# Eight modulation units summed on VectorE by output features

## The diff under test

Units 6 and 7 go from TensorE in attention 0 to VectorE in the feed-forward's down part, with both lanes; units 8 and 9 go from there to projection 1, which now holds four units, two chunks in each of its steps 1 to 8. All summed units are laid out with output features on the partitions: a chunk is 2 x 128 outputs by 1024 contraction elements, and one `tensor_tensor_reduce` multiplies it by silu(c), broadcast to all partitions as a row, and sums along the row straight into the column of `MODC`. The reductions, row copies and row turns of these units are gone. The broadcast rows come by DMA from GpSimd's queue (`CROWS`, `CROWL`), and ScalarE takes their Silu.

```diff
-MOD_PRE, MOD_ATT0, MOD_ATT = 2, 4, 4
-SUMMED = (2, 3, 8, 9, 10, 11)
+MOD_PRE, MOD_ATT0, MOD_ATT = 2, 4, 2
+SUMMED = (2, 3, 6, 7, 8, 9, 10, 11)
...
-        MSUM0 = sb("MSUM0", [P, 2, D], F32, R0 + 66 * K)
-        MSUM1 = sb("MSUM1", [P, 2, D], F32, 32 * K)
-        MSUM2 = sb("MSUM2", [P, 2, D], F32, R0 + 60 * K)
-        ROWS0 = sb("ROWS0", [P, 2, 2, P], F32, R0 + 80 * K)
-        ROWS1 = sb("ROWS1", [P, 2, P], F32, R0 + 56 * K)
+        CROWS = sb("CROWS", [P, 2, D], F32, R0 + 66 * K)
+        CROWL = [sb(f"CROWL{s}", [P, D], F32, at) for s, at in enumerate((R0 + 60 * K, 32 * K))]
+        WASTEL = [sb(f"WASTEL{t}", [P, D], F32, at * K) for t, at in enumerate((36, 40))]
+        WASTE = [sb(f"WASTE{t}", [P, D], F32, R0 + at * K) for t, at in enumerate((74, 58))]
...
-        def mod_sum(u, lane):
-
-            if u < MOD_ATT0:
-                return MSUM0[:, lane, :]
-            return (MSUM1 if u < 10 else MSUM2)[:, u % 2, :]
+        def mod_rows_before(u):
+
+            return sum(n not in SUMMED for n in range(u))
 
         def mod_lanes(u):
 
-            return range(2 if u < MOD_ATT0 else 1)
+            return range(2 if u < 8 else 1)
 
         def summed_at(part, step):
 
             steps = {"in": {i: [4 * 2 + i - 1] for i in range(1, 9)},
-                     "down": {1: [32], 2: [33], 3: [34, 35], 4: [36, 37], 5: [38, 39]},
-                     "in1": {3: [40], 4: [41], 5: [42], 6: [43], 7: [44], 8: [45], 9: [46, 47]}}
+                     "down": {i: [24 + i - 1] for i in range(1, 9)},
+                     "in1": {i: [32 + 2 * (i - 1), 33 + 2 * (i - 1)] for i in range(1, 9)}}
...
             gp.wait_ge(s_modused, MQ * MOD_PRE)
+            gp.dma_start(CROWS[:, :, :].rearrange("p s d -> p (s d)"),
+                         vecs[96:112].rearrange("r q -> (r q)").partition_broadcast(P)).then_inc(s_crow, 16)
             rows = ZP[:, 0:ZL]
...
+                if p == 2:
+                    gp.wait_ge(s_mul, FT)
+                    for s in range(2):
+                        gp.dma_start(CROWL[s][:, :], vecs[96 + 8 * s:104 + 8 * s].rearrange("r q -> (r q)")
+                                     .partition_broadcast(P)).then_inc(s_crow, 16)
...
+                if m == MQ * MOD_ATT0:
+                    pe.wait_ge(s_modused, m)
...
-            def mod_reduce(u):
-
-                bank, at = mod_place(u)
-                pe.wait_ge(s_modsum, SUMMED.index(u) + 1)
-                pe.wait_ge(s_modrow, u)
-                for lane in mod_lanes(u):
-                    one = CN[:, C_ONE + lane * LANE:C_ONE + (lane + 1) * LANE]
-                    for j in range(4):
-                        last = mm(PS[j * LANE:(j + 1) * LANE, bank, at:at + 256], one,
-                                  mod_sum(u, lane)[:, j * 256:(j + 1) * 256],
-                                  start=lane == 0, stop=lane == len(mod_lanes(u)) - 1)
-                last.then_inc(s_modred, 1)
 
...
-                    pe.wait_ge(s_modrow, 10)
-                    pe.wait_ge(s_modc, 10)
+                    pe.wait_ge(s_fold, 2)
...
-                    if c == 4:
-                        mod_reduce(2)
-                    if c == 6:
-                        mod_columns(2)
-                    if c == C_IN1 + 7:
-                        mod_reduce(10)
...
-                mod_reduce(3)
...
-                    if i == DU + 2:
-                        pe.wait_ge(s_yread, y_read[1] + 3)
-                        mod_reduce(8)
-                    if i == DU + 3:
-                        mod_columns(8)
-                    if i == DU + 4:
-                        mod_reduce(9)
...
+                    if c == 0:
+                        act.wait_ge(s_crow, 16)
+                        fn(CROWS[:, :, :], CROWS[:, :, :], ACT.Silu).then_inc(s_csilu, 1)
...
                     gate_out(1, 0)
                     gate_out(1, 1)
+                    act.wait_ge(s_crow, 48)
+                    for s in range(2):
+                        fn(CROWL[s][:, :], CROWL[s][:, :], ACT.Silu).then_inc(s_csilu, 1)
...
 
                 for m in summed_at(part, step):
                     u, q = divmod(m, MQ)
-                    w = raw("mod", m).rearrange("p (k n) -> p k n", k=2)
+                    l, seg = divmod(u, 6)
+                    w = raw("mod", m).rearrange("p (t k) -> p t k", t=2)
+                    lanes = len(mod_lanes(u))
+                    rows = [CROWS[:, 0, :], CROWS[:, 1, :]] if u < MOD_ATT0 else [r[:, :] for r in CROWL]
+                    waste = WASTE if u < MOD_ATT0 else WASTEL
                     if q == 0:
-                        dve.wait_ge(s_silu, 2)
-                        if u < MOD_ATT0:
-                            dve.wait_ge(s_modred, SUMMED.index(u))
-                        elif u < 10:
-                            dve.wait_ge(s_prod, NPROD)
+                        dve.wait_ge(s_csilu, 1 if u < MOD_ATT0 else 3)
+                    if m == MQ * (MOD_ATT0 + MOD_ATT):
+                        dve.wait_ge(s_prod, NPROD)
+                    dve.wait_ge(s_modused, m)
                     dve.wait_ge(*landed("mod", m))
-                    for k in range(2):
-                        for lane in mod_lanes(u):
-                            acc, s = mod_sum(u, lane), ST[:, 2 * q + k, lane:lane + 1]
-                            if (q, k) == (0, 0):
-                                last = v.tensor_scalar(acc, w[:, k, :], s, None, ALU.mult)
-                            else:
-                                last = v.scalar_tensor_tensor(acc, w[:, k, :], s, acc, ALU.mult, ALU.add)
-                            if (k, lane) != (1, mod_lanes(u)[-1]):
-                                link(last)
+                    for t in range(2):
+                        for lane in range(lanes):
+                            last = v.tensor_tensor_reduce(out=w[:, t, :] if lane == lanes - 1 else waste[t][:, :], in0=w[:, t, :],
+                                                          in1=rows[lane], scale=1.0, scalar=0.0, op0=ALU.mult,
+                                                          op1=ALU.add,
+                                                          accum_out=MODC[:, l, 8 * seg + 2 * q + t, lane:lane + 1])
                     last.then_inc(s_modused, 1)
-                    dve.wait_ge(s_modused, m + 1)
                     if q == MQ - 1:
-                        v.memset(SM[:, 220:221], 0.0).then_inc(s_modsum, 1)
+                        dve.wait_ge(s_modused, m + 1)
+                        cols = MODC[:, l, 8 * seg:8 * seg + 8, 0:lanes]
+                        bias = VT[:, 48 * l + 8 * seg:48 * l + 8 * seg + 8].unsqueeze(2).to_broadcast([P, 8, lanes])
+                        v.tensor_tensor(cols, cols, bias, ALU.add).then_inc(s_modc, 1)
...
-                fold(0, 3, 0)
-                fold(1, 0, 1).then_inc(s_fold, 1)
+                fold(0, 3, 0).then_inc(s_fold, 1)
...
                 mod_products("down", i)
+                if i == 9:
+                    dve.wait_ge(s_modc, 8)
+                    fold(1, 0, 1).then_inc(s_fold, 1)
...
-    w = w.reshape(DEPTH, MQ, 2, P, 6, 2, 4, P)
-    first = w[0, :, :, :, 0:2].swapaxes(3, 4)
-    units = np.concatenate([first, w[0, :, :, :, 2:6], w[1]], axis=3)
-    return np.ascontiguousarray(units.transpose(3, 0, 2, 1, 5, 4, 6)).reshape(MOD_UNITS, MQ, P, CW)
+    by_rows = w.reshape(DEPTH, MQ, 2, P, 6, 2, 4, P)
+    first = by_rows[0, :, :, :, 0:2].swapaxes(3, 4)
+    units = np.concatenate([first, by_rows[0, :, :, :, 2:6], by_rows[1]], axis=3)
+    units = np.ascontiguousarray(units.transpose(3, 0, 2, 1, 5, 4, 6)).reshape(MOD_UNITS, MQ, P, CW)
+    for u in SUMMED:
+        l, seg = divmod(u, 6)
+        by_columns = w.reshape(DEPTH, D, 6, D)[l, :, seg, :].T.reshape(MQ, 2, P, D)
+        units[u] = by_columns.swapaxes(1, 2).reshape(MQ, P, CW)
+    return units
```

More of the change, by code:

```diff
@@ L67 @@
 C_ID, C_MA, C_MB, C_COS, C_SIN, C_IOTA = 0, 128, 640, 704, 960, 1216
-C_ONE, LANES_ONE = 1224, 64
-C_ALL = C_ONE + LANES_ONE
+C_ALL = 1224
 NS = 3
@@ L108, in shape_constants @@
     cn[:, C_IOTA:C_IOTA + 8] = np.arange(8, dtype=np.float32)
-    for lane in range(2):
-        cn[:, C_ONE + lane * LANE + lane] = 1.0
     return cn
@@ L367, in mod_row @@
                 return ROWS_PRE[:, u, 0:256].rearrange("p (h q) -> p h q", h=2)
-            if u < MOD_ATT0:
-                return ROWS0[:, u % 2, :, :]
-            if u >= 10:
-                return ROWS1[:, :, :]
             return ROWS_AT[:, 4 + u % 2 * 2:6 + u % 2 * 2, TOK - P:TOK]
@@ L377, in mod_place @@
                 return 6 + u, 0
-            return (4 if u in (8, 9) else 7), 0
+            return 7, 0
         def column_place(u):
@@ L498, in trunk @@
         s_silu = sem("silu_c_ready")
-        s_modsum = sem("mod_products_summed")
-        s_modred = sem("mod_sums_in_psum")
+        s_crow = sem("c_rows_landed")
+        s_csilu = sem("silu_c_rows_ready")
         s_modrow = sem("mod_row_copied")
@@ L1074, in mod_columns @@
```

(46 more changed lines are left out.)

## The computation

```python
def trunk_sketch(x, c, ctx, c_ctx, p):          # cut from the reference
    for l in range(2):
        m  = silu(c)     @ w_mod[l] + b_mod[l]  # 6 x 1024: shift, scale, gate, twice
        mc = silu(c_ctx) @ w_mod[l] + b_mod[l]
        h  = x * (1 + scale) + shift
        x  = layernorm(alpha * x + gate * mixer(h))      # projection, attention, output projection
        h  = x * (1 + scale2) + shift2
        x  = layernorm(alpha * x + gate2 * ffn_or_moe(h))
```

## Baseline

| | before |
|---|---|
| median of 3 runs | 1709.61 us (1708.64 to 1710.76) |
| profiled execution | 1707.02 us, span 1704.6 us |
| TensorE (PE) busy | 1605.0 us, 94% |
| VectorE (DVE) busy | 954.5 us, 56% |
| ScalarE (ACT) busy | 653.2 us, 38% |
| attention 0, 200 to 225 us | PE 25.00, DVE 20.37, ACT 19.46 of 25 us |
| projection 1, 680 to 700 us | PE 17.70, DVE 19.59, ACT 7.01 of 20 us |
| projection 1, 700 to 720 us | PE 20.00, DVE 19.58, ACT 6.01 of 20 us |

### Its profile

The page is one execution under the profiler, slowest core; times in us unless marked ns, Lnnn a source line. Parts: engine busy times, 40 slices in busy tenths (PEclk is TensorE's granted clock), DMA queues, the critical chain, the costliest instruction groups (busy, mean ns, idle before and its releaser), DMA issues.

```text
span 1704.6 us, 27651 instructions
## 1 busy us (share of the span) xinstructions
PE 1605.0 (94%) x11164; PEld 1199.4 (70%) x11164; DVE 954.5 (56%) x1366; ACT 653.2 (38%) x958; POOL 28.7 (2%) x49
## 2 busy tenths in 40 slices
PE   5999999999999989999999999999989999898897
PEld 3886678999998777786766677766556666665563
DVE  2777856999996766966643333433543232223356
ACT  2325763544444325226642333333332332233241
POOL 1200000000000000000000000000000000000000
PEclk8999999999999999999999999999999999999999
DMA  9966532233334642562599999999999999999997
GB/s 365 223 216 249 194 103 74 75 100 100 99 112 165 219 147 75 190 229 75 192 363 414 420 413 406 405 398 420 417 421 420 420 421 420 418 416 420 421 389 284
DMA packets 110397, 481.89 MB, mean 283 GB/s; under 512 B 8218, under 2 KB 45256, under 8 KB 60736
## 3 DMA queue, kind: packets, MB, share of 16 engines
q1 hardware_dynamic: 107680, 472.63, 70.8%
q0 software_dynamic: 2592, 7.51, 1.9%
HBM read 477.24 MB, written 2.87 MB: 282 GB/s over the span
## 4 chain that ended last, share of the span: by engine, by line
PE 65%; DMA 14%; DVE 10%; ACT 5%; issue 5%; SPq 0%; DVEq 0%; ACTq 0%
PE PS L1060 16%; PE PS L1062 15%; PE PS L1061 15%; DMA RAWB<-in_w_exp_up 7%; PE PS L1737 5%; DMA RAWB<-in_w_exp_down 3%; ACT BH L2435 2%; DMA RAWA<-in_w_exp_down 2%; PE PS L1809 2%; PE PS L1363 2%; PE PS L1373 1%; PE PS L1092 1%; PE PS L1385 1%; DVE RAWBL L3428 1%; DVE WL L3116 1%
## 5 line engine op out<-in xcount | busy, mean ns | idle before, releaser
L3428 DVE TENSOR_TENSOR RAWBL<-RAWB,BH 128x2048 fp32r<-128x2048 f32 x44 | 100.9, 2292 | 265.5 <-ACT BH L2435 265.5
L3428 DVE TENSOR_TENSOR RAWAL<-RAWA,BH 128x2048 fp32r<-128x2048 f32 x40 | 91.7, 2292 | 195.3 <-ACT BH L2435 194.3
L1060 PE MATMUL PS<-HH,WH 128*128 128x256 f32 (+1 forms) x600 | 192.0, 320 | 9.6 <-DVE WL L2699 3.4
L1060 PE MATMUL PS<-BH,HE 128*128 128x512 f32 x448 | 181.9, 406 | 10.0 <-DVE RAWBL L3428 9.9
L1061 PE MATMUL PS<-HL,WH 128*128 128x256 f32 (+1 forms) x600 | 190.1, 317 | 0.0
L1062 PE MATMUL PS<-HH,WL 128*128 128x256 f32 (+1 forms) x600 | 190.1, 317 | 0.0
L1062 PE MATMUL PS<-BH,LE 128*128 128x512 f32 x448 | 176.1, 393 | 0.0
L2435 ACT ACTIVATE BH<-RAWB 128x2048 fp32r<-128x2048 f32 x44 | 84.3, 1915 | 228.2 <-DMA RAWB<-in_w_exp_up 129.5
L2435 ACT ACTIVATE BH<-RAWA 128x2048 fp32r<-128x2048 f32 x40 | 76.6, 1914 | 208.6 <-DMA RAWA<-in_w_exp_up 131.1
L2627 DVE TENSOR_TENSOR WL<-RAW,WH 128x2048 fp32r<-128x2048 f32 (+1 forms) x41 | 91.8, 2239 | 107.2 <-ACT WH L2006 106.7
L1060 PEld LDWEIGHTS PS<-HH,WH 128*128 128x128 f32 x600 | 114.8, 191 | 22.0 <-issue 4.8
(11 more groups left out here) (419 smaller groups left out, 3181.7 us busy)
## 6 DMA issues: line engine op xcount, KB each, us to landing
RAWB<-in_w_exp_up SPq DMA_DIRECT2D x106, 1024.0 KB, 10.4
RAWA<-in_w_exp_up SPq DMA_DIRECT2D x106, 1024.0 KB, 10.5
RAWA<-in_w_exp_down SPq DMA_DIRECT2D x56, 1024.0 KB, 10.1
RAWB<-in_w_exp_down SPq DMA_DIRECT2D x56, 1024.0 KB, 9.8
RAW<-in_w_mod SPq DMA_DIRECT2D x48, 1024.0 KB, 4.9
RAW<-in_w_ffn_up SPq DMA_DIRECT2D x22, 1024.0 KB, 5.5
RAW<-in_w_in_c SPq DMA_DIRECT2D x12, 1024.0 KB, 5.2
RAW<-in_w_ffn_down SPq DMA_DIRECT2D x10, 1024.0 KB, 5.1
```

The costliest lines, as they stand in the source:

```text
L1060: mm(ps, ah, bh, start=start, stop=False)
L3428: v.tensor_tensor(expert_low(big_place(a, i, end), i), expert_raw(big_place(a, i, end), i), BH[:, a % 2, :].bitcast(F32), ALU.subtract).th ...
```

## Forecast, written ahead of the run

TensorE was taken to set the pace in projection 0 and first attention, VectorE in mid second feed-forward and projection 1; -9 - 1 + 2 + 12 = +4 to +5 us, so 1714.5 us, range 1704 to 1725.

## Measured

About level: a run takes 0.46% more time than it did.

The changed kernel takes 1717.37 us in the median of six runs (1714.45 to 1723.96), the kernel before 1710.31 us (1708.64 to 1710.76). The ratio is 1.0046, with a 95% interval of 1.0028 to 1.0064: slower by 7.1 us, where 4.9 us were forecast; the time is inside the range of the prediction, 2.9 us above its likeliest value.

The account below looks back on a forecast made before the run.

Parts of the forecast that it names:

- projection 0 and attention 0, chunks, reductions and turns gone: TensorE in projection 0 and first attention: eight of sixteen chunks leave, 6 us; reductions and row turns, 3 us; minus 9 us.
- Silu of the broadcast rows in projection 0: ScalarE's queue in projection 0: the Silu of the broadcast c rows may wait for a late transfer; plus 2 us.
- down part: Second feed-forward part: the wait ending in unit 8's row turn goes, four products, about 5 us, precede the residual; minus 1.
- projection 1: Steps 1 to 5: ten chunks, 26 us of VectorE, replace three; 14 us lost, less 2 for reductions and turns; plus 12.
- The other way to the end, 1702 us: Whole kernel: products nearer 1.1 us, projection 1 loses only 6 us, Silu waits for nothing, attention yields 11 us; 1702 us.

## Review

### Why the prediction was right: a full VectorE at the head of projection 1

The main cause is that the first steps of projection 1 had no VectorE time left. A step of the projection works on one weight chunk, which VectorE has to split for TensorE; it also rotates queries and scales the residual rows there. Ten chunks of modulation products were put into its steps 1 to 5, and TensorE waited for the weight splits behind them: 11.7 us in four waits, against 2.4 us in two before. The stage grew from 121.82 to 133.56 us. Three runs take this apart. With the new way of summing and every unit left in its old place the stage took 119.97 us and the kernel 1703.74 us. With two units moved into projection 1 from there, and no other change, the stage grew just as much, to 133.57 us, and the kernel to 1713.81 us. With the changed kernel's own 32 products and 16 loads in steps 4 to 10 of projection 1 instead of 1 to 8, the stage took 119.98 us, and the kernel fell from 1717.37 to 1705.33 us.

Term by term, as forecast and as measured between the same instructions:

| term | forecast, us | measured, us |
|---|---|---|
| projection 0 and attention 0, chunks, reductions and turns gone | -9 | -3.5 with the next |
| Silu of the broadcast rows in projection 0 | +2 | about +1.3, in the sum above |
| down part | -1 | +0.1, and -0.7 in the norm behind it |
| projection 1 | +12 | +11.7 |
| sum | +4 to +5 | +7.7 by stages, +7.1 in the medians |

The number by itself confirms little: the range of the forecast, 1704 to 1725 us, also holds the time of the kernel before. What the runs confirm is the place of the loss and its size. The sum came out too low, nearly all of it by one term, attention.

- **Projection 1: right in place and size.** The forecast said that ten chunks would take 26 us of VectorE where three took 7, that the weight split of chunk 7 would come 18 us late (26 less 7 is 19), that 14 us of it would reach TensorE beyond 4 us of slack, and that 2 us of reductions and row turns would go. Measured: the ten chunks took 23.9 us and the three 7.4, and that split came 16.5 us later than before. Against the kernel with the new summing in the old places it came 17.1 us later, and the stage lost 13.6 us, so the slack was 3.5 us. What the forecast did not name is that a third of the loss is no waiting: TensorE's idle time grew by 9.3 us (4.2 to 13.5 us), and another 4.3 us came from slower matmuls after the waits. TensorE was busy 120.04 us for the work that takes 115.77 us when the products come later, and the granted clock was 0.90 and 0.96 in the mean of the first two stretches instead of 1.00. The 1.9 us of reductions and turns did go (121.82 to 119.97 us). In sum 9.3 + 4.3 - 1.9 = 11.7.
- **Attention 0: the step that failed.** The forecast counted 6 us for eight modulation chunks of 1.00 us each that leave TensorE, allowing for a VectorE busy 20.37 of 25 us, and 3 us for the reductions and row turns there and in projection 0. Moving the chunks off TensorE gave 3.2 us (384.62 to 381.43 us, against the kernel with the new summing in the old places), and the other pieces gave 0.3 us. Without the chunks VectorE carries the chain of waits for 11.3 us in the middle of the stage, where TensorE had carried it, and in the wide groups of heads behind that a group fell from 7.06 to 6.65 us, 0.41 of each 1.00 us. VectorE had a fifth of its time free, but TensorE waits for its results in a fixed order, and the share does not say when they come.
- **The down part: right in sum, partly by luck.** The forecast let the 4.6 us wait for a row turn go and put four products, about 5 us, ahead of the residual of step 6. With the new summing in the old places the stage fell from 116.39 to 110.16 us, more than that wait, since the slow matmuls behind it went too. In the changed kernel the four products of step 6 took it all back (116.45 us): TensorE idled 4.65 us, with twelve matmuls of 0.43 us instead of 0.23 behind. The forecast left out the slow matmuls on both sides, and they cancel.
- **Projection 0: cost and gain cancel.** The forecast gave 2 us to the Silu of the broadcast rows. It takes 1.91 us in ScalarE's queue without waiting for its transfer, the next weight split comes 1.8 us later, and TensorE, full before from 53 to 75 us, idles 1.3 us (20.66 of 22 us busy). A reduction of 1.00 us and a row turn are gone from the stage, and it is as long as before to 0.04 us.
- **The other way to the end, 1702 us, did not happen.** It wanted products nearer 1.1 us, a Silu that waits for nothing, 6 us lost in projection 1 and 11 us gained in attention. The products came every 1.15 us and the Silu did not wait, yet projection 1 lost 11.7 us and attention gave 3.5 with projection 0.
- **Memory traffic and the ring of four buffers are not the main cause.** ScalarE waited 33.8 us for weight chunks in projection 1 of the changed kernel, which looks like it. Eight extra loads without products lengthened the stage by 3.45 us and not by 13.6, and with all loads and the products in later steps it lost nothing.

### What to carry to other kernels

Work that is taken off a full engine is paid for at the place where it lands: look there for the step, not for the stage, in which the receiving engine has time. In projection 1 the same 32 products made the stage 13.6 us longer in steps 1 to 8 than in steps 4 to 10 (133.56 and 119.98 us), with the same busy total of VectorE. And a change that joins a better way of summing with a new placement wants to be tried in parts: here the summing alone gained 7 us and the placement lost 13.6 us.

### What the runs showed of the hardware

The fused multiply-and-sum (shown as a custom VectorE instruction with a short accumulator read of 0.08 us behind it) takes 1.22 us for 128x1024 float32 and starts every 1.15 us within a chunk; the accumulator read hides behind the next one. Four of the old scalar-times-tensor instructions in their chain, on 128x1024 float32 too, took 5.24 us, 1.31 us each.

Waits cost TensorE twice here. In the down part of the changed kernel an idle time of 4.65 us was followed by matmuls of 0.43 us instead of 0.23 until 622.9 us, with a granted clock of 0.51 from 617.4 to 623.0 us: the lower of the two clock levels, 1.2 in place of 2.4 GHz. The Trainium skill, "TensorE: Matmul & The Clock Gate", Part 1, says that the array's clock falls to 1.2 GHz when it is idle and comes back to 2.4 GHz under work. This trace agrees: 0.43 to 0.23 is near two to one. In projection 1 of the changed kernel matmuls that ran slower behind the waits (granted clock 0.57 from 680 to 688 us, behind an idle time of 6.07 us) made up 4.3 of the 13.6 us that the early steps lose.
